# A hybrid recurrent trunk on one core: the key turn by heads in another PSUM bank, two additions as one, new orders on four engines

## The chip, the core and the metric

The kernel runs on one core of one Trainium2 chip. The metric is the device time of one execution in microseconds; the time of a kernel is the median of its executions. The profiler records one further execution, and every row of a trace quoted here comes from that one. TensorE has a matmul part (PE) and a weight-load part (PEld) in the profile; DVE is VectorE, ACT is ScalarE, POOL is GpSimd, SP issues most DMAs.

## What is computed

Two layers over 1,024 prompt frames and 64 sample frames of 1,024 channels, in fp32. Layer 0 is an RG-LRU block and a convolutional FFN, layer 1 is RWKV-7 time mixing and a second convolutional FFN. The change lies wholly in the time mixing of layer 1, whose recurrence for each of 16 heads is

```
sa = einsum('bhij,bhj->bhi', s, aa_t)
s  = s * w_t + sa * bb_t + v_t * k_t
y  = einsum('bhij,bhj->bhi', s, r_t)
```

## The kernel before

**The stage.** The 1,088 frames are cut into 17 chunks of 64, and the recurrence is solved chunk by chunk: inside a chunk the coupling of the frames is a triangular 64x64 matrix whose inverse is built by six doublings, and between chunks only a 64x64 state is handed on. Two heads share the 128 partitions (a pair), so there are eight pairs. Each pair is cut into three batches of 6, 6 and 5 chunks; 24 such batches are the jobs. The program runs intervals numbered -3 to 24. In interval `job` TensorE works on three jobs at once: it finishes `job` (transfer matrices, states, outputs), inverts the matrices of `job+1`, and forms the products of `job+2`; ScalarE and VectorE already prepare keys of `job+3` and normalise the outputs of `job-1`. There is no loop on the chip: each engine's program is written out by a Python function `interval(job)` that calls small functions in a fixed order by hand, and engines meet only in semaphores (`wait_ge` on a counter that another engine's instruction raises). The order of calls is therefore the order of the queue of each engine.

**TensorE, `interval` from L1481.** Almost every product is a 64x64 tile: head 0 uses partitions 0 to 63, head 1 the others, and an output half of PSUM is chosen too, so that four quarters of the array can work side by side. `forward(k)` and `turned(k)` are the doublings (from one half into the other half); `solve`, `move`, `lower`, `link_state`, `link_out` and the column sums (`means`, `variances`, `key_squares`, `bonus_sums`) stay in their half; `spread` and `value_turn` cross over. `fresh_out` and `fresh_state` use all 128 rows. `key_turn` transposes two 64x64 blocks per chunk and head, as 64x128 tiles, for both heads into banks 3 and 4. The order before ends with

```
key_turn()
link_state(4)
link_out(4)
turned_alone(5)
link_out(5)
link_state(5)
lowers_and_spreading()
```

`lowers_and_spreading` interleaves `lower(i)` (the raw triangular matrices of `job+2`) with `spread(i)`. The next interval starts with `means()` and `turned_alone(0)`; the latter waits for `near()` on VectorE (L2185), a predicated copy into FIRST of what `lower` left in banks 3 and 4.

**What waits on what.** `link_state(i)` multiplies the state by the transfer matrix PT and `link_out(i)` by the reading matrix RT; both are additions of VectorE (`transfer`, `reading`) onto what `move` left in PSUM: PT is that plus the identity, RT that plus slot 1 of AR. AR has two slots of 64 columns per chunk. `state(i)` on VectorE scales each new state and releases the next link. `products(g)` fill banks 3 and 4 in groups of four chunks, `masked(g)` on VectorE empties them into G. `value_turn` transposes the values into bank 7, ScalarE's `values()` empties it (two instructions, counter k_vt), and `spread` later uses bank 7, emptied by `spread_out` (k_rae). ScalarE's `turned(k)` copies the result of doubling k-1 from bank 5 to MT, VectorE's `mask(k)` that of the forward doubling from bank 6 to B; `forward(k)` and `turned(k)` on TensorE wait for both. `keys()` on ScalarE (L997) empties the key turn into G with one instruction. ScalarE uses Ln in `group_ln` and `norm_ln`, Exp in `decay_in`, `growth`, `group_exp` and `norm_exp`; everything else there is Copy, Identity or Square.

**In the trace** all TensorE products of the stage stand on L1503 (the helper `mul`) except the key turn (L1683); ScalarE stands on L509, VectorE's additions on L1815, GpSimd on L1188. Names are out<-moving,stationary: `PS<-G,FIRST` is turned(0), `PS<-FIRST,G` forward(0), `PS<-RA,MT` solve, `PS<-IST,VV` value_turn, `PS<-B,MT` forward, `PS<-MT,B` turned, `PS<-G,W` move, `PS<-G,UV` fresh_out, `PS<-UV,G` fresh_state (128 rows) or spread (64 rows), `PS<-AR,BK` products, `PS<-IST,BK` key_turn, `PS<-BK,AR` lower, `PS<-SS,PT` link_state, `PS<-RT,SS` link_out, `PS<-Y,CO` means, `PS<-X,CO` key_squares or bonus_sums. An fp32 product is two loads and two matmuls; the transposes of the key turn are one each.

Of the kernel before, what the change touches and what calls it, by code (L numbers as in the profile page):

```python
# [166 lines left out]
def build(nc, io):  # L167
    ctx = ExitStack()
    with ctx:
# [41 lines left out]
        AR = at("AR", [NCH, 2, CHUNK], o); o += NCH * 512  # L211
# [5 lines left out]
        RT = at("RT", [6, CHUNK], o); o += BW * 4  # L217
        PT = at("PT", [6, CHUNK], o); o += BW * 4
        B = [at(f"B{s}", [6, CHUNK], o + BW * 4 * s) for s in range(2)]; o += 2 * BW * 4
        FIRST = at("FIRST", [6, CHUNK], o); o += BW * 4  # L220
# [26 lines left out]
        SIN = at("SIN", [CHUNK], o); o += 256  # L247
        assert o <= c_at, (o, c_at)
# [5 lines left out]
        def sum_parts(m):  # L254
# [13 lines left out]
            k_ra k_rae k_w k_we k_sae k_rp k_rt k_pp k_q k_ch k_s k_y k_ys  # L268
# [234 lines left out]
        def _(act):  # L503
# [360 lines left out]
            def interval(job):  # L864
# [146 lines left out]

                scaled_key()
                turned_removal()
                key_square()
                key_factor()
                turned(1)
                decay_in()
# [16 lines left out]
                values()  # L1034
# [4 lines left out]
                keys()  # L1039
                outputs_y()  # L1040
                norm_exp()
# [41 lines left out]
        def _(pool):  # L1083
# [106 lines left out]
            def interval(job):  # L1190
# [69 lines left out]
                receptance()  # L1260
                grown_key()
                grown_taken()
                if job == JOBS:
                    pool.wait_ge(*t.at("k_pp", JOBS))
                    w_lo()
# [14 lines left out]
        def _(pe):  # L1280
# [200 lines left out]
            def interval(job):  # L1481
# [111 lines left out]
                def link_state(i):  # L1593

                    c = a + i
                    if not has_s or c >= z or c == 0:
                        return
                    link_ready(c)
                    if i == 0:
                        held(("k_pp", job + 1))  # L1600
                    for h in range(HEADS):
                        mul(tile(0, h, i), PT[HALF[h], i, :], source(c)[HALF[h], :], "k_ch", False)

                def link_out(i):

                    c = a + i
                    if not has_s or c >= z or c == 0:
                        return
                    link_ready(c)
                    if i == 0:  # L1610
                        held(("k_rt", job + 1))
                    for h in range(HEADS):
                        mul(tile(1, h, i), source(c)[HALF[h], :], RT[HALF[h], i, :], "k_y" if c == z - 1 else None, False)

# [34 lines left out]
                def products(g):  # L1649

                    if not has_p:
                        return
                    ga, gz = groups(pb, 4)[g]
                    if g == 0:
                        held(("k_bk", q + 1), ("k_bkh", q + 1), ("k_bk1", q + 1), ("k_arr", q + 1), ("k_ar", q + 1),
                             *([("k_rt", job + 1), ("k_pp", job + 1)] if has_s else [("k_nm", inv + 1), ("k_ra0", inv + 1)] if has_l else []))
                    else:
                        held(("k_gm", 2 * q + 1))
                    for i in range(ga, gz):
                        for s in range(2):  # L1660
                            for h in range(HEADS):
                                mul(tile(3 + h, (h + s) % 2, i - ga, P), BK[HALF[h], i, s if h == 0 else 2 - s, :],
                                    AR[HALF[h], i, :, :].rearrange("p s c -> p (s c)"), "k_g" if i == gz - 1 else None)

                def value_turn():

                    if not has_p:
                        return
                    pe.wait_ge(*t.next(f"dma_in{pb}", 10 if pb == NB - 1 else 5))
                    held(("k_rae", max(inv, 0)))  # L1670
                    for i in range(pa, pz):
                        for h in range(HEADS):
                            mul(tile(7, 1 - h, i - pa), VV[HALF[h], i * CHUNK:(i + 1) * CHUNK], IST[HALF[h], :],
                                "k_tv" if i == pz - 1 else None)

                def key_turn():

                    if not has_p:
                        return
                    held(("k_gm", 2 * q + 2))  # L1680
                    for i in range(pa, pz):
                        for h in range(HEADS):
                            mm = pe.transpose(PS[:, 3 + h, (i - pa) * CHUNK:(i - pa + 1) * CHUNK],  # L1683
                                              BK[HALF[h], i, h:h + 2, :].rearrange("p s c -> p (s c)"), IST[HALF[h], :])
                            if i == pz - 1:
                                mm.then_inc(*t.made("k_tb"))

                def lower_begin():

                    if has_p:  # L1690
                        held(("k_bkt", q + 1), ("k_eye", 1))
# [8 lines left out]
                def spread_begin():  # L1700

                    if has_l:
                        held(("k_rae", inv), ("k_vt", 2 * min(q, JOBS - 1) + 2))
# [16 lines left out]
                def forward_1_and_variances():  # L1720
# [7 lines left out]
                def turned_1_and_moves():  # L1728

                    turned_begin(1)  # L1730
                    moves_begin()
                    for i in range(6):
                        turned(1, i)
                        move(i)

                def forward_4_and_bonus_sums():

                    forward_begin(4)
                    for i in range(6):
                        if i == 3:  # L1740
                            bonus_sums()
                        forward(4, i)

                def lowers_and_spreading():

                    lower_begin()
                    spread_begin()
                    for i in range(6):
                        lower(i)
                        spread(i)  # L1750

                def forward_alone(k):

                    forward_begin(k)
                    for i in range(6):
                        forward(k, i)

# [10 lines left out]
                forward_1_and_variances()  # L1768
# [24 lines left out]
                link_out(5)  # L1793
                link_state(5)
                lowers_and_spreading()
# [3 lines left out]
            for name, n_ in (("k_gln", JOBS), ("k_s", KT * NCH), ("k_ys", JOBS), ("k_rt", JOBS), ("k_pp", JOBS)):  # L1799
# [9 lines left out]
        def _(dve):  # L1809
# [338 lines left out]
            def interval(job):  # L2148
# [105 lines left out]
                def transfer():  # L2254

                    if has_s:
                        dve.wait_ge(*t.at("k_rp", 2 * job + 2))
                        tt(PT[:, 0:z - a, :], pair(z - a, 1), wide(IST[:, :], z - a), ALU.add, "k_pp", own=False)

                def reading():  # L2260

                    if has_s:
                        dve.wait_ge(*t.at("k_rp", 2 * job + 2))
                        tt(RT[:, 0:z - a, :], pair(z - a, 0), AR[:, a:z, 1, :], ALU.add, "k_rt", own=False)

# [21 lines left out]
                near()  # L2287
                scan()
                centred()
                mask(1)  # L2290
                mask(2)
                removal()
                key()
                grown_half()
                transfer()
                reading()
                floor()
                mask(3)
                state(0)
                weighted()  # L2300
                masked(0)
                mask(4)
                state(1)
                state(2)
                masked(1)
                state(3)
                mask(5)
                state(4)
                bonus()
                state(5)  # L2310
# [156 lines left out]
```

## Time and profile before

| | us |
|---|---|
| median of 3 executions (lowest to highest) | 3098.05 (3096.76 to 3098.19) |
| the profiled execution | 3098.73 |
| its span, first to last instruction | 3096.9 |
| PE busy / PEld busy in the span | 2966.1 / 2870.8 |
| DVE / ACT / POOL busy | 1755.0 / 1022.1 / 939.2 |

The 1.8 us between the profiled execution's time and its span lie around the program. The stage that the change touches reaches from about 1640 to 2096 us of the span. An engine's busy time is a union of its instructions; a PE that is always busy can still have only two of its four quarters at work.

### The profile page before, as it was taken

The numbers are of one execution on the slowest core, as the hardware profiler recorded it, in microseconds if no ns is written. First come the engines' busy times: TensorE is split into PE (matmuls) and PEld (weight loads), VectorE is DVE, ScalarE is ACT, GpSimd is POOL, SyncE is SP. The second block draws the span as 40 slices with busy tenths as digits, with TensorE's granted clock in tenths as the row PEclk, the third lists the DMA queues.
The fourth block names the chain that finished last, engine by engine and source line by source line (L and its number), as shares of the span: only waits on it lengthen the run. The fifth ranks groups of instructions, "written<-read, shape, count | busy, mean of one in ns | idle before, by whom it ended". The sixth has DMA issues, their size and how long they took to land.

```text
span 3096.9 us, 63576 instructions
## 1 busy us (share of the span) xinstructions
PE 2966.1 (96%) x27602; PEld 2870.8 (93%) x27602; DVE 1755.0 (57%) x1813; ACT 1022.1 (33%) x1281; POOL 939.2 (30%) x525
## 2 busy tenths in 40 slices
PE   8999999999999999879998999998999999999998
PEld 7899999999999998879997878888999999999997
DVE  7765766555556567612114666663565555656557
ACT  6533411111111112543325778773311111111113
POOL 1322232322222224313223555542232222222231
PEclk9999999999999999999999999998999999999999
DMA  3111111111111111052232223222111111111112
GB/s 109 46 45 41 36 49 42 42 48 42 48 42 48 42 43 34 23 228 85 91 109 89 74 76 88 74 58 87 42 42 48 42 48 42 48 42 42 48 42 72
DMA packets 88671, 185.46 MB, mean 60 GB/s; under 512 B 29024, under 2 KB 53088, under 8 KB 88416
## 3 DMA queue, kind: packets, MB, share of 16 engines
q1 hardware_dynamic: 81504, 154.73, 16.3%
q10 hardware_dynamic: 6912, 26.84, 2.1%
q8 instruction: 219, 3.59, 0.5%
q14 instruction: 36, 0.29, 0.0%
HBM read 145.01 MB, written 36.53 MB: 59 GB/s over the span
## 4 chain that ended last, share of the span: by engine, by line
PE 81%; DVE 13%; ACT 4%; issue 1%; POOL 1%; DMA 0%; DVEq 0%; SPq 0%; ACTq 0%; POOLq 0%
PE PS L1293 65%; PE PS L1503 11%; DVE T L1815 3%; DVE X L1815 2%; DVE T L1830 2%; PE PS L1429 2%; ACT T L509 1%; ACT L509 1%; DVE HL L1825 1%; PE PS L1383 1%; DVE T L1825 1%; PE PS L1345 1%; DVE T L1820 1%; DVE T L1957 1%; DVE X L1825 1%
## 5 line engine op out<-in xcount | busy, mean ns | idle before, releaser
L1090 POOL TENSOR_TENSOR WL<-RAW,WH 128x1024 fp32r<-128x1024 f32 x204 | 494.9, 2426 | 1397.1 <-ACT WH L509 1393.5
L1293 PE MATMUL PS<-HH,WH 128*128 128x364 f32 x3456 | 772.2, 332 | 33.7 <-DVE HL L1815 13.1
L1293 PE MATMUL PS<-HH,WL 128*128 128x364 f32 x3456 | 768.1, 331 | 0.0
L1293 PE MATMUL PS<-HL,WH 128*128 128x364 f32 x3456 | 765.4, 330 | 0.0
L1293 PEld LDWEIGHTS PS<-HH,WH 128*128 128x128 f32 x3456 | 601.8, 189 | 42.5 <-issue 15.3
L1293 PEld LDWEIGHTS PS<-HH,WL 128*128 128x128 f32 x3456 | 606.7, 189 | 0.0
L1293 PEld LDWEIGHTS PS<-HL,WH 128*128 128x128 f32 x3456 | 603.7, 189 | 0.0
L509 ACT ACTIVATE WH<-RAW 128x1024 fp32r<-128x1024 f32 x204 | 216.6, 1062 | 826.5 <-PE PS L1293 810.3
L1815 DVE TENSOR_TENSOR T<-PS,T 128x1092 f32<-128x1092 f32 x110 | 142.5, 1296 | 551.8 <-PE PS L1293 535.4
L1815 DVE TENSOR_TENSOR X<-PS,X 128x1092 f32<-128x1092 f32 (+2 forms) x240 | 292.8, 1220 | 235.0 <-PE PS L1293 216.6
L1293 PE MATMUL PS<-PH,WH 128*128 128x364 f32 x1248 | 278.4, 331 | 10.1 <-DVE X L1815 5.2
L1293 PE MATMUL PS<-PL,WH 128*128 128x364 f32 x1248 | 277.1, 330 | 0.0
L1293 PE MATMUL PS<-PH,WL 128*128 128x364 f32 x1248 | 276.8, 330 | 0.0
L1090 POOL TENSOR_TENSOR PL<-T,PH 128x1092 fp32r<-128x1092 f32 x56 | 142.7, 2549 | 433.2 <-ACT PH L509 433.2
L1825 DVE SCALAR_TENSOR_TENSOR T<-T,FP 128x1092 f32<-128x1092 f32 x192 | 264.4, 1377 | 6.8
L1293 PEld LDWEIGHTS PS<-PH,WH 128*128 128x128 f32 x1248 | 215.3, 189 | 18.7 <-DVE X L1815 15.6
L509 ACT ACTIVATE PH<-T 128x1092 fp32r<-128x1092 f32 x56 | 62.6, 1118 | 482.6 <-DVE T L1815 482.5
L1293 PEld LDWEIGHTS PS<-PH,WL 128*128 128x128 f32 x1248 | 218.6, 189 | 0.0
L1293 PEld LDWEIGHTS PS<-PL,WH 128*128 128x128 f32 x1248 | 217.3, 189 | 0.0
L1830 DVE COPY T<-FP 128x2 f32<-128x2 f32 x96 | 206.8, 2154 | 3.3
L509 ACT ACTIVATE T<-T 128x1092 f32<-128x1092 f32 (+2 forms) x61 | 67.3, 1103 | 307.4 <-DVE T L1825 307.2
L1815 DVE TENSOR_TENSOR T<-T 128x1092 f32<-128x1092 f32 (+2 forms) x113 | 152.8, 1352 | 14.5 <-ACT T L509 6.3
(186 smaller groups left out, 3252.3 us busy)
## 6 DMA issues: line engine op xcount, KB each, us to landing
RAW<-weights SPq DMA_DIRECT2D x204, 512.0 KB, 3.6
scratch<-T ACTq DMA_DIRECT2D x31, 546.0 KB, 3.0
scratch<-SR ACTq DMA_DIRECT2D x14, 546.0 KB, 2.9
X<-xT SPq DMA_DIRECT2D x8, 546.0 KB, 7.8
T<-scratch_m SPq DMA_DIRECT2D x8, 512.0 KB, 3.8
KK<-scratch SPq DMA_DIRECT2D x16, 192.0 KB, 2.9
LW<-scratch SPq DMA_DIRECT2D x16, 192.0 KB, 2.6
AA<-scratch SPq DMA_DIRECT2D x16, 192.0 KB, 3.3
```

The costliest lines, as they stand in the source:

```text
L509: act.activation(out, in_, func, bias=bias, scale=scale).then_inc(*t.made(event, n))
L1090: pool.tensor_tensor(out, full, hi, ALU.subtract).then_inc(*t.made(event))
L1293: mm = pe.matmul(acc[:, j, :], a, b[:, j * CW:(j + 1) * CW], start=(i == 0 and q == 0), stop=(i == len(blocks) - 1 and q == 2))
L1345: mm = pe.matmul(ACC[(m + q) % 2][:, j, :], GW[f % 2][:, q, :], U[f % 2][:, j * CW:(j + 1) * CW], start=True, stop=True)
L1383: mm = pe.matmul(ACC[m % 2][:, j, :], wt[:, c, :], p[:, r, j * CW:(j + 1) * CW], start=(k == 0 and q == 0), stop=(k == 1 and q == 2))
L1429: mm = pe.matmul(acc[:, j, :], w, x[:, k, j * CW + c:(j + 1) * CW + c], start=(k == 0 and i == 0), stop=(k == KT - 1 and i == 5))
L1503: mm = pe.matmul(out, lhsT, rhs, start=first, stop=True, skip_group_check=True)
L1815: dve.tensor_tensor(out, a, b, op).then_inc(*t.made(event, n))
L1820: dve.tensor_scalar(out, a, s1, s2, op1, op2).then_inc(*t.made(event))
L1825: dve.scalar_tensor_tensor(out=out, in0=a, scalar=s, in1=b, op0=op1, op1=op2).then_inc(*t.made(event, n))
L1830: dve.tensor_copy(out, a).then_inc(*t.made(event))
L1957: dve.tensor_tensor_scan(LS[f % 2], LR, LS[f % 2], 0.0, ALU.mult, ALU.add).then_inc(*t.made("post"))
```

## The change

It does six things, all in the time-mixing stage:

1. `key_turn()` becomes `key_turn(h)`: one head at a time, both into bank 7. Head 0 stands behind `turned(2)` and ahead of `products(0)` and waits for k_vt (the values have left bank 7); head 1 stands behind `link_state(4)` and waits until ScalarE has emptied head 0. `keys(h)` on ScalarE is likewise two instructions. `lower` then waits for `masked(1)`, not for `keys`; `value_turn` waits for the second `keys` in the first intervals, `spread` for it always.
2. `transfer` and `reading` become one addition of 128 x (chunks x 128) columns into RP, with a third slot of AR that holds the identity; the slot is filled once, in job 0, by one copy on VectorE. Links of both kinds wait for this one addition (k_pp).
3. TensorE's order: `turned(5)` is interleaved with `lower`, `spread` follows alone; `key_squares` stands in the middle of `turned(2)`; `bonus_sums` stands alone behind `link_state(2)`; `move(i)` is issued ahead of `turned(1, i)`; `link_out(0)` comes right behind `fresh_state`, ahead of `forward(2)`, and the other links move by a block or two.
4. ScalarE's order: `turned_removal` first; `key_square` moves from the head of the interval to behind `turned(2)`; `decay_in` behind `solved_values`; `turned(2)` ahead of `group_ln`; `values` ahead of `turned(3)`; `norm_exp` from the end to behind `turned(4)`.
5. VectorE's order: `centred` ahead of `scan`, `key` between `mask(1)` and `mask(2)`, `floor` behind `state(0)`, the states about one place earlier.
6. GpSimd's `receptance` goes behind `grown_taken`. FIRST moves to another place in SBUF.

```diff
-                def keys():
+                def keys(h):
                     if has_p:
-                        act.wait_ge(*t.next("k_tb", 2))
-                        run(G[:, pa:pz, :, 2 * CHUNK:].rearrange("p n h c -> p h n c"),
-                            PS[:, 3:5, 0:(pz - pa) * CHUNK].rearrange("p h (n c) -> p h n c", c=CHUNK), ACT.Copy, "k_bkt", own=False)
+                        act.wait_ge(*t.next("k_tb"))
+                        run(G[:, pa:pz, h, 2 * CHUNK:], bank(7, pz - pa), ACT.Copy, "k_bkt", own=False)
...
-                scaled_key()
                 turned_removal()
-                key_square()
+                scaled_key()
                 key_factor()
                 turned(1)
-                decay_in()
                 centred_square()
                 solved_values()
+                decay_in()
                 solved_keys()
                 growth()
+                turned(2)
+                key_square()
                 last_spill()
                 group_ln()
-                turned(2)
+                values()
                 turned(3)
                 norm_ln()
                 group_exp()
                 turned(4)
-                values()
+                norm_exp()
+                keys(0)
                 affine()
                 turned(5)
-                keys()
+                keys(1)
                 outputs_y()
-                norm_exp()
                 spread_out()
...
-                def key_turn():
+                def key_turn(h):
-                    held(("k_gm", 2 * q + 2))
+                    if h == 0:
+                        held(("k_bk", q + 1), ("k_bkh", q + 1), ("k_bk1", q + 1), ("k_vt", 2 * q + 2))
+                    else:
+                        held(("k_bkt", 2 * q + 1))
                     for i in range(pa, pz):
-                        for h in range(HEADS):
-                            mm = pe.transpose(PS[:, 3 + h, (i - pa) * CHUNK:(i - pa + 1) * CHUNK],
+                        mm = pe.transpose(PS[:, 7, (i - pa) * CHUNK:(i - pa + 1) * CHUNK],
...
                 means()
                 turned_alone(0)
                 forward_0_and_solve()
                 value_turn()
                 variances_and_forward_1()
                 fresh_out()
-                turned_1_and_moves()
+                moves_and_turned_1()
                 fresh_state()
-                key_squares()
+                link_out(0)
                 forward_alone(2)
-                turned_alone(2)
                 link_state(0)
+                turned_2_and_key_squares()
+                key_turn(0)
+                link_state(1)
                 products(0)
-                link_out(0)
                 forward_alone(3)
+                link_out(1)
                 turned_alone(3)
-                link_state(1)
-                link_out(1)
+                link_state(2)
+                bonus_sums()
+                link_out(2)
                 products(1)
-                link_state(2)
-                forward_4_and_bonus_sums()
-                link_out(2)
-                turned_alone(4)
                 link_state(3)
                 link_out(3)
-                key_turn()
+                forward_alone(4)
+                turned_alone(4)
                 link_state(4)
+                key_turn(1)
                 link_out(4)
-                turned_alone(5)
+                link_state(5)
                 link_out(5)
-                link_state(5)
-                lowers_and_spreading()
+                turned_5_and_lowers()
+                spread_alone()
...
-                def transfer():
-                        tt(PT[:, 0:z - a, :], pair(z - a, 1), wide(IST[:, :], z - a), ALU.add, "k_pp", own=False)
-                def reading():
-                        tt(RT[:, 0:z - a, :], pair(z - a, 0), AR[:, a:z, 1, :], ALU.add, "k_rt", own=False)
+                def transfer_and_reading():
+                        if job == 0:
+                            copy(AR[:, :, 2, :], IST[:, :].unsqueeze(1).to_broadcast([P, NCH, CHUNK]), "k_unit", own=False)
+                            dve.wait_ge(*t.at("k_unit", 1))
+                        tt(RP[:, 0:z - a, :, :], PAIR[:, 0:(z - a) * P].rearrange("p (n s c) -> p n s c", s=2, c=CHUNK),
+                           AR[:, a:z, 1:3, :], ALU.add, "k_pp", own=False)
```

## Rows read from the trace of the kernel before

**Rows 1.** Busy time by engine in intervals 1 to 20, with TensorE's granted clock.
```profile
1692.78:2050.51 357.73, 336.98 (x10470) 294.08 (x10462) 242.04 (x494) 280.40 (x542) 203.83 (x199) 1.00 0.27 75
```
**Rows 2.** Instructions that write FIRST: one predicated copy for each job.
```profile
L2192 DVE COPY_PREDICATED FIRST<-LV,PS x24: 517/587/596, 1660.2 to 2067.8; 128x384 f32<-128x384 int32 x16, 128x320 f32<-128x320 int32 x8
```
**Rows 3.** Who waited for whom in intervals 1 to 20: us, times, longest.
```profile
PEld PS L1503 <- issue: 23.9, 64, 1.7
...
PEld PS L1503 <- DVE FIRST L2192: 14.2, 20, 0.7
```
**Rows 4.** Weight loads in order of time, interval 10: start, us, loads merged.
```profile
1858.42 0.17 PEld L1503 LDWEIGHTS PS<-FIRST,G 64*64 64x64 f32 x2 [0.43 <-issue]
...
1859.40 0.20 PEld L1503 LDWEIGHTS PS<-IST,VV 64*64 64x64 f32 x4
...
1862.65 0.19 PEld L1503 LDWEIGHTS PS<-MT,B 64*64 64x64 f32 x4
...
1863.61 0.78 PEld L1503 LDWEIGHTS PS<-UV,G 128*64 128x64 f32 x24 [0.17 <-issue]
...
1865.87 0.89 PEld L1503 LDWEIGHTS PS<-AR,BK 64*64 64x64 f32 x32
...
1869.30 0.14 PEld L1503 LDWEIGHTS PS<-X,CO 64*64 64x64 f32 x2
...
1870.64 0.45 PEld L1683 LDWEIGHTS PS<-IST,BK 64*128 64x128 f32 x12
1871.16 0.19 PEld L1503 LDWEIGHTS PS<-SS,PT 64*64 64x64 f32 x4
...
1871.43 0.60 PEld L1503 LDWEIGHTS PS<-MT,B 64*64 64x64 f32 x18
...
1872.16 0.14 PEld L1503 LDWEIGHTS PS<-BK,AR 64*64 64x64 f32 x2
...
1874.41 0.78 PEld L1503 LDWEIGHTS PS<-G,FIRST 64*64 64x64 f32 x24 [0.75 <-DVE FIRST L2192]
1875.10 0.16 PEld L1503 LDWEIGHTS PS<-FIRST,G 64*64 64x64 f32 x2
```
**Rows 5.** Matmuls in order of time: end of interval 9, then key_squares in interval 10.
```profile
1853.92 0.74 PE L1503 MATMUL PS<-MT,B 64*64 64x64 f32 x18
...
1855.58 0.27 PE L1503 MATMUL PS<-BK,AR 64*64 64x128 f32 x1 [0.47 <-issue]
...
1864.46 0.54 PE L1503 MATMUL PS<-X,CO 64*64 64x384 f32 x2
...
1864.83 0.49 PE L1503 MATMUL PS<-X,CO 64*64 64x384 f32 x2
```
**Rows 6.** VectorE in order of time, interval 10.
```profile
1863.75 0.56 DVE L1815 TENSOR_TENSOR PT<-PS,IST 128x384 f32<-128x384 f32 x1 [0.27 <-PE PS L1503]
...
1867.12 1.23 DVE L1815 TENSOR_TENSOR G<-PS,CO 128x1024 f32<-128x1024 f32 x1
...
1873.76 0.59 DVE L2192 COPY_PREDICATED FIRST<-LV,PS 128x384 f32<-128x384 int32 x1 [0.61 <-PE PS L1503]
```
**Rows 7.** ScalarE in order of time, interval 10.
```profile
1862.18 1.28 ACT L509 ACT_TABLE_LOAD   x1
1863.48 0.49 ACT L509 ACTIVATE Q<-PS 128x384 f32<-128x384 f32 x1
1863.87 0.43 ACT L509 ACTIVATE MT<-PS 128x320 f32<-128x320 f32 x1
...
1869.00 1.00 ACT L509 ACTIVATE UV<-PS 64x384 f32<-64x384 f32 x2
```
**Rows 8.** ScalarE in order of time, interval -2: norm_exp's table load.
```profile
1657.68 0.81 ACT L509 ACTIVATE G<-PS 128x768 f32<-128x768 f32 x1 [3.45 <-PE PS L1683]
1658.51 1.28 ACT L509 ACT_TABLE_LOAD   x1
```
**Rows 9.** The copy of the identity into a slot of BK, once, ahead of the stage.
```profile
L1830 DVE COPY BK<-IST x1: 757/757/757, 1641.4 to 1641.4; 128x1088 f32<-128x1088 f32 x1
```

More of the change, by code:

```diff
@@ L216, in build @@
         W = at("W", [6, CHUNK], o); o += BW * 4
-        RT = at("RT", [6, CHUNK], o); o += BW * 4
-        PT = at("PT", [6, CHUNK], o); o += BW * 4
+        RP = at("RP", [6, 2, CHUNK], o); o += 2 * BW * 4
         B = [at(f"B{s}", [6, CHUNK], o + BW * 4 * s) for s in range(2)]; o += 2 * BW * 4
-        FIRST = at("FIRST", [6, CHUNK], o); o += BW * 4
         assert o <= p_at
@@ L247, in build @@
         SIN = at("SIN", [CHUNK], o); o += 256
+        FIRST = at("FIRST", [6, CHUNK], o); o += BW * 4
         assert o <= c_at, (o, c_at)
@@ L1010, in outputs_y @@
                         run(Y[:, a:z, :], bank(1, z - a), ACT.Copy, "k_ys", own=False)
+                turned_removal()
                 scaled_key()
-                turned_removal()
-                key_square()
                 key_factor()
                 turned(1)
-                decay_in()
                 centred_square()
@@ L1259, in interval @@
                 taken_key()
-                receptance()
                 grown_key()
                 grown_taken()
+                receptance()
                 if job == JOBS:
@@ L1610, in link_out @@
                     if i == 0:
-                        held(("k_rt", job + 1))
+                        held(("k_pp", job + 1))
                     for h in range(HEADS):
-                        mul(tile(1, h, i), source(c)[HALF[h], :], RT[HALF[h], i, :], "k_y" if c == z - 1 else None, False)
+                        mul(tile(1, h, i), source(c)[HALF[h], :], RP[HALF[h], i, 0, :], "k_y" if c == z - 1 else None, False)
                 def forward_begin(k):
@@ L1669, in value_turn @@
                     pe.wait_ge(*t.next(f"dma_in{pb}", 10 if pb == NB - 1 else 5))
-                    held(("k_rae", max(inv, 0)))
+                    held(("k_rae", inv) if inv > 0 else ("k_bkt", 2 * q))
                     for i in range(pa, pz):
@@ L1702, in spread_begin @@
                     if has_l:
-                        held(("k_rae", inv), ("k_vt", 2 * min(q, JOBS - 1) + 2))
+                        held(("k_rae", inv), ("k_vt", 2 * inv + 2), ("k_bkt", 2 * min(q, JOBS - 1) + 2))
                 def spread(i):
@@ L1726, in forward_1_and_variances, with moves_and_turned_1, turned_2_and_key_squares, turned_5_and_lowers @@
                         forward(1, i)
-                def turned_1_and_moves():
+                def moves_and_turned_1():
+                    moves_begin()
                     turned_begin(1)
-                    moves_begin()
                     for i in range(6):
+                        move(i)
                         turned(1, i)
-                        move(i)
-                def forward_4_and_bonus_sums():
-                    forward_begin(4)
+                def turned_2_and_key_squares():
+                    turned_begin(2)
                     for i in range(6):
                         if i == 3:
-                            bonus_sums()
-                        forward(4, i)
-                def lowers_and_spreading():
+                            key_squares()
+                        turned(2, i)
+                def turned_5_and_lowers():
+                    turned_begin(5)
                     lower_begin()
-                    spread_begin()
                     for i in range(6):
+                        turned(5, i)
                         lower(i)
-                        spread(i)
                 def forward_alone(k):
@@ L1756, in forward_alone, with spread_alone @@
                         forward(k, i)
+                def spread_alone():
+                    spread_begin()
+                    for i in range(6):
+                        spread(i)
                 def turned_alone(k):
@@ L2287, in interval @@
                 near()
+                centred()
                 scan()
-                centred()
                 mask(1)
+                key()
                 mask(2)
                 removal()
-                key()
                 grown_half()
-                transfer()
-                reading()
-                floor()
+                transfer_and_reading()
                 mask(3)
                 state(0)
+                floor()
+                state(1)
                 weighted()
                 masked(0)
+                state(2)
                 mask(4)
-                state(1)
-                state(2)
+                state(3)
                 masked(1)
-                state(3)
                 mask(5)
                 state(4)
+                state(5)
                 bonus()
-                state(5)
                 inverse()
```

26 lines of the change are left out of this document (12 added, 14 removed).

## The prediction, made before the changed kernel was run

> **What bounds the kernel now.** I read the busy times of the stage first. In intervals 1 to 20 TensorE is busy 337.0 of 357.7 us at a granted clock of 1.00, that is 2.4 GHz, while VectorE, ScalarE and GpSimd stand at 242, 280 and 204 [rows 1]. So TensorE's queue sets the stage; the others count only where it waits for them. The predicated copies into FIRST give the pace: 24 of them from 1660.2 to 2067.8, so 407.6 / 23 = 17.7 us for an interval [rows 2]. 0.2% of the whole time is 6.2 us, about what a measurement can tell from no change; over the 21 intervals that carry all work it is 0.3 us for one. The list of waits names the largest single releaser, FIRST: 14.2 us in 20 waits, 0.7 each; 23.9 us more have no releaser that the profile shows, and I leave these as they are [rows 3]. Last I read the weight loads of one interval in order and cut it at four points: from turned(5) to the next forward(0), to fresh_state, to products(0), to turned(5) again [rows 4]. One reading matters for all that follows: blocks that stay in their half and blocks that cross over run side by side. forward(0) with solve, 44 loads of both kinds, let the next block in after 0.98 us (1858.42 to 1859.40), hardly longer than one kind alone needs (turned(0) to forward(0), 0.69) [rows 4].
>
> **Part 1: turned(5) to forward(0), a gain of 0.9.** Now this takes 3.67 (1871.43 to 1875.10) [rows 4], and at the end of interval 9 it took 4.50 less a stall of 0.47, so 4.03 [rows 4, 5]; mean 3.85. turned(5) runs alone (0.73 to lower), then lower with spread, then TensorE waits for FIRST. After the change turned(5), which crosses over, runs beside lower, which does not. near starts 1.60 behind lower's start (1872.16 to 1873.76) and takes 0.59 [rows 4, 6]; turned(0) follows 2.25 behind lower's start and forward(0) 0.69 later [rows 4]. Now counted from turned(5) itself that is 2.94. In the meantime spread runs alone, then means, from 0.98 on, so they cost nothing as long as FIRST is late. VectorE must put the inverse ahead of near: turned(5) beside lower ends about 1.1 behind its start, the addition takes some 0.55, done at 1.65, so near is not held by more than 0.05. On ScalarE turned_removal no longer stands behind another activation, so the 0.43 ahead of forward(0) at 1858.42 [rows 4] should not come back. Bounds: 0.7 (the smaller of the two readings) to 1.1.
>
> **Part 2: forward(0) to fresh_state, nothing.** decay_in now stands between the solved values and the solved keys, which puts move up to 0.4 later if ScalarE is the bound there; fresh_out with its 24 loads of 128 rows (as fresh_state, 0.85 to the next block [rows 4, 5]) runs in that time, so I take 0 and keep 0.4. key on VectorE is an addition that fits the time in which it waits for forward(1). move ahead of turned(1) changes no sum, only turned(1)'s end, by 0.1.
>
> **Part 3: fresh_state to products(0), a loss of 1.5.** Now 2.26 (1863.61 to 1865.87) [rows 4]. After the change key_turn(0) stands in it, and two chains lead to it, told on interval 10's clock.
>
> TensorE's own: fresh_state ends its issue at 1864.46 [rows 5]. link_out(0) then needs RP, the one addition. Its price is not in the trace; PT's 128x384 takes 0.56, the masking of 128x1024 takes 1.23 [rows 6]. Those are the bounds; between them in proportion to the columns 768 take 0.96. So two additions of 0.56 become one of 0.96, but the first user waits for all of it. It starts where PT's does, 1863.75, and is there at 1864.76: a wait of 0.3 (none in each third interval, whose first chunk has no link). forward(2) takes 0.66, half of turned(2) 0.33, then key_squares 0.86 (1864.46 to 1864.83 plus 0.49) [rows 5]. The transposes use 64x128 tiles, across both halves, so they can't start before the sums are through: 1864.8 + 0.66 + 0.33 + 0.86 = 1866.65.
>
> ScalarE's: turned(1)'s last loads stand at 1862.65 plus 0.19 [rows 4]; with one matmul of 0.27 [rows 5], the 0.1 above and a semaphore its result is free at about 1863.2. Then turned(2), key_square, the table load, group_ln, and the two instructions of values stand in one queue. With 0.43, 0.49, 1.28, 0.49 and 1.00 [rows 7], less 0.1 where one activation overlaps the next (1863.48 plus 0.49 against 1863.87 [rows 7]), that is 3.5: k_vt at 1866.7. Now the load lies in the time in which ScalarE waits for turned(1) (1862.18 to 1863.46 [rows 7]); after the change it can't, if the load goes where its function stands. Interval -2 shows that it does: ScalarE waited 3.45 us ahead of the copy of the keys and only then loaded the table for the Exp behind it [rows 8].
>
> Both chains end at 1866.7. The key turn of one head costs what that of both costs now, since the two strips run side by side: 0.52 to the next block (1870.64 to 1871.16) [rows 4]; half of that is the lower bound. With link_state(1) at 0.1 products(0) stands at 1867.3, 3.7 behind fresh_state: plus 1.45. Bounds: plus 1.0 (half a turn, no wait for the sums) to plus 1.8.
>
> **Part 4: products(0) to turned(5), a gain of 0.1.** Now 5.56 [rows 4]. The second half of the key turn stays where the whole one was, at the same price. bonus_sums now lies within forward(4) (1869.30 [rows 4]); alone it takes two passes of 0.37 (1864.46 to 1864.83 [rows 5]), 0.74. But it stands ahead of products(1), which waits for masked(0), 1.23 long until 1868.35 [rows 6], so about 0.6 of it covers a wait that is there anyway. link_out(0) has left (0.1), and the states come a place earlier. keys(0) on ScalarE has forward(4) and turned(4) to hide behind; if that cover failed, key_turn(1) would wait 0.5. I take minus 0.1, bounds minus 0.8 (bonus hidden and all waits for masks and states gone) and plus 0.7 (bonus all exposed).
>
> **Once.** The identity slot is a copy of 1,088 columns in job 0, 0.76 by its like [rows 9], on VectorE ahead of RP: 0.8. receptance behind grown_taken is due only at products(0), which is later now: 0. No DMA is added or moved; SP's loads wait for products and the bonus, both with room.
>
> **The sum.** -0.9 + 0 + 1.45 - 0.1 = +0.45 for an interval; 21 times that is 9.5, with the copy 10.3. Against the profiled execution (span 3096.9, 3098.73 in all) that is 3109.0; that execution lies 0.7 above the median, so the forecast is 3108, slower by 0.3%.
>
> **A rule weighed.** Each interval switches tables twice; a load takes 1.28 and the next activation starts 1.30 behind the load's start (1862.18 to 1863.48) [rows 7]. The Trainium skill, "ScalarE: Activation LUTs", section "What ACT_TABLE_LOAD costs", counts 1283 ns for the load and about 1380 ns more for a drain with each switch. The row has the load and no drain. By the page, part 3 would be longer by 1.38 and the sum would stand at 39 us; by the row it stays at 10.
>
> **Rivals.** (a) Faster: part 4 is where it would come from. If bonus_sums runs beside blocks that cross over, as it does within forward(4) now, and the earlier states take the waits away, part 4 gives 0.7; with the front of part 1 at 0.9 and part 3 at 1.1 because the sums don't hold the transposes, an interval is 0.5 shorter: 3098 - 10 = 3088. For it speaks that TensorE's list of waits is long [rows 3]; against it that bonus_sums and the links behind it use the same halves. It decides at products(0) to turned(5): under 4.9. Chance 0.26. (b) Nothing: part 3 at its lower end, 1.0, and the rest as above, sum 0.0: 3099; chance 0.23. (c) Slower by more: the outputs' way (group_exp, normed, affine, with_bonus, then the units by GpSimd) starts later, since group_ln stands behind turned(2); if the units are 0.5 late for turned(0), 10 us come on top: 3119; chance 0.09. (d) The switch on ScalarE costs another load's length, 1.28, on part 3's chain: 27 us on top, 3135. The page's drain would act so; the row speaks against it. Chance 0.02.
>
> **Chances.** The forecast has 0.40. Slower by over 0.2%: 0.40 + 0.09 + 0.02 = 0.51; within 0.2%: 0.23; faster: 0.26. The range takes in (a), (b) and (c): from 3086 (a's time with 0.1 more of part 1) to 3125 (parts 3 and 4 each 0.35 above the forecast, 15 us, and 2 us of stalls); the forecast's own is 3104 to 3122.
>
> **What would show it.** Right: PE waits for FIRST shrink and turned(5) to forward(0) reads 2.9; a table load stands between key_square and group_ln; key_turn(0) waits for k_vt or the sums, and products(0) stands 3.7 behind fresh_state; products(0) to turned(5) 5.4. Wrong: products(0) less than 3.2 behind fresh_state, or products(0) to turned(5) under 5.

## The result and the profile after

The changed kernel takes 3122.72 us (3119.57 to 3123.78, 4 executions) against 3098.12 us of the kernel before on the same chip: 1.0075 times as long, 95% interval 1.0062 to 1.0088. The profiled execution took 3123.38, its span is 3121.6, that is 24.7 more than before.

The busy times of intervals 1 to 20 (stretch, its length, PE, PEld, DVE, ACT, POOL busy with their instructions, granted clock, DMA share, GB/s):

```profile
1693.78:2071.91 378.13, 347.03 (x10467) 298.17 (x10465) 261.88 (x474) 288.88 (x560) 203.16 (x198) 1.00 0.26 71
```

Against [rows 1] the stretch is 20.4 longer at the same clock of 1.00, and the counts of loads differ by 3 in over 10,000, so TensorE has no more work. Of the 20.4 the weight-load part spends 16.3 idle (63.7 before, 80.0 after); the other 4.1 are busy time, a union, so the same loads lie less side by side. The stretch starts 1.0 later. The list of its waits in that stretch (us, times, longest):

```profile
PEld PS L1502 <- issue: 37.9, 102, 1.5
PEld PS L1502 <- DVE FIRST L2200: 13.3, 19, 0.9
PEld PS L1684 <- issue: 10.5, 19, 0.7
```

Line 1684 is the key turn: it waits 10.5 us, where the whole key turn waited 0.2 before, and 14 us are new on the other line that has no releaser named [rows 3]. The waits for FIRST have hardly changed. The weight loads of interval 10 in order of time (L1502 in place of L1503, RP in place of PT and RT), the same cut points as in [rows 4]:

```profile
1862.40 0.17 PEld L1502 LDWEIGHTS PS<-MT,B 64*64 64x64 f32 x2
...
1864.94 0.66 PEld L1502 LDWEIGHTS PS<-G,FIRST 64*64 64x64 f32 x20 [0.89 <-DVE FIRST L2200]
1865.58 0.17 PEld L1502 LDWEIGHTS PS<-FIRST,G 64*64 64x64 f32 x2
...
1870.05 0.20 PEld L1502 LDWEIGHTS PS<-MT,B 64*64 64x64 f32 x4
...
1870.79 0.78 PEld L1502 LDWEIGHTS PS<-UV,G 128*64 128x64 f32 x24 [0.17 <-issue]
1872.29 0.22 PEld L1502 LDWEIGHTS PS<-RP,SS 64*64 64x64 f32 x4 [0.71 <-issue]
...
1872.99 0.46 PEld L1502 LDWEIGHTS PS<-MT,B 64*64 64x64 f32 x12
1873.52 0.17 PEld L1502 LDWEIGHTS PS<-X,CO 64*64 64x64 f32 x2
...
1874.54 0.45 PEld L1684 LDWEIGHTS PS<-IST,BK 64*128 64x128 f32 x6 [0.67 <-issue]
1875.05 0.14 PEld L1502 LDWEIGHTS PS<-SS,RP 64*64 64x64 f32 x2
1875.08 0.14 PEld L1502 LDWEIGHTS PS<-AR,BK 64*64 64x64 f32 x2
...
1880.46 0.16 PEld L1502 LDWEIGHTS PS<-MT,B 64*64 64x64 f32 x2
```

In this interval the four parts read 3.18, 5.21, 4.29 and 5.38. One interval is a sample (5 or 6 chunks, a first link or none), so the table takes the mean over intervals 2 to 21, each worked out from the start of the first weight load of the named blocks, for every kernel of this study:

| us for one interval | turned(5) to forward(0) | to fresh_state | to products(0) | to turned(5) | sum |
|---|---|---|---|---|---|
| before | 3.92 | 5.34 | 2.38 | 6.20 | 17.84 |
| after | 3.26 | 5.38 | 4.43 | 5.86 | 18.93 |
| load_back | 3.24 | 5.45 | 3.68 | 5.93 | 18.30 |
| pool_second | 3.25 | 5.31 | 4.40 | 5.83 | 18.79 |
| both | 3.25 | 5.26 | 3.39 | 5.85 | 17.75 |
| tail_undone | 3.47 | 5.28 | 4.42 | 5.81 | 18.98 |
| merged_alone | 3.88 | 5.35 | 2.29 | 6.20 | 17.72 |
| sums_early | 3.18 | 5.33 | 3.66 | 5.90 | 18.07 |
| bonus_in | 3.24 | 5.46 | 3.41 | 5.88 | 17.99 |
| all_four | 3.28 | 5.44 | 3.68 | 5.90 | 18.30 |
| square_back | 3.25 | 5.48 | 3.38 | 5.90 | 18.01 |
| turn_later | 3.20 | 5.35 | 3.22 | 6.48 | 18.25 |

After less before: -0.66 + 0.04 + 2.05 - 0.34 = +1.09; 21 intervals make 22.9, with the 1.0 ahead of interval 1 23.9 of the 24.7. The whole loss lies between fresh_state and products(0); the first and the fourth part gain.

What stands there, ScalarE first, in order of time:

```profile
1870.75 0.44 ACT L508 ACTIVATE MT<-PS 128x320 f32<-128x320 f32 x1 [1.05 <-PE PS L1502]
1871.09 0.52 ACT L508 ACTIVATE X<-X 128x384 f32<-128x384 f32 x1
1871.62 1.28 ACT L508 ACT_TABLE_LOAD   x1
1872.92 0.49 ACT L508 ACTIVATE Q<-PS 128x384 f32<-128x384 f32 x1
1873.43 0.99 ACT L508 ACTIVATE UV<-PS 64x384 f32<-64x384 f32 x2
```

These are turned(2), key_square, the table load, group_ln (Q<-PS) and values (UV). group_ln reads the bank of the column sums; it ends at 1873.41, and key_squares, the next writer of that bank, loads at 1873.52 in the middle of turned(2). values ends at 1874.42, the key turn begins at 1874.54. Interval 10 is no exception: over intervals 2 to 21 the sums load 0.11 or 0.12 behind the end of group_ln in 18 of the 19 that have them, also where no first link waits for RP, and the key turn loads 0.11 or 0.12 behind the end of values in 18 of 20. VectorE and then GpSimd in the same interval:

```profile
1869.80 1.38 DVE L1823 TENSOR_TENSOR BK<-X,Z 64x384 f32<-64x384 f32 x1 [0.24 <-ACT Z L508]
1871.21 0.96 DVE L1823 TENSOR_TENSOR RP<-PS,AR 128x768 f32<-128x768 f32 x1
```

```profile
1869.78 0.99 POOL L1187 TENSOR_TENSOR BK<-KK,Z 128x384 f32<-128x384 f32 x1 [2.39 <-ACT Z L508]
```

VectorE's grown_half (BK<-X,Z) and GpSimd's product are released by the same activation (growth), GpSimd starts 0.02 earlier, and grown_half takes 1.38. Before, GpSimd's product was released by VectorE's key (KK), in all 20 intervals, and started 0.12 behind grown_half in interval 10 (1863.04 against 1862.92); key now stands earlier. The list of waits, before and then after:

```profile
POOL BK L1188 <- DVE KK L1815: 41.6, 20, 2.4
```

```profile
POOL BK L1187 <- ACT Z L508: 46.7, 20, 5.2
```

All 24 of grown_half, before and then after (ns, lowest/median/highest):

```profile
L1815 DVE TENSOR_TENSOR BK<-X,Z x24: 487/554/556, 1650.5 to 2056.8; 64x384 f32<-64x384 f32 x16, 64x320 f32<-64x320 f32 x8
```

```profile
L1823 DVE TENSOR_TENSOR BK<-X,Z x24: 1041/1242/1385, 1649.9 to 2077.9; 64x384 f32<-64x384 f32 x16, 64x320 f32<-64x320 f32 x8
```

So RP starts 0.42 behind fresh_state where PT started 0.14 behind it [rows 4, 6], and link_out(0) waits 0.71 for it.

### The profile page after: what moved, and what is told of

It is laid out like the page before. It is cut to its first block, busy times and chain, and to the rows that moved or that the text cites. A ratio compares the mean times of both kernels' runs of the same rounds, so it can differ in the third digit from the quotient of the medians.

```text
span 3121.6 us, 63627 instructions
## 1 busy us (share of the span) xinstructions
PE 2982.0 (96%) x27602; PEld 2879.2 (92%) x27602; DVE 1776.8 (57%) x1790; ACT 1032.5 (33%) x1305; POOL 941.6 (30%) x525
## 4 chain that ended last, share of the span: by engine, by line
PE 79%; DVE 13%; ACT 6%; issue 1%; DMA 1%; POOL 1%; DVEq 0%; SPq 0%; ACTq 0%; POOLq 0%
PE PS L1292 65%; PE PS L1502 10%; DVE T L1823 3%; DVE X L1823 2%; DVE T L1838 2%; PE PS L1428 2%; ACT T L508 2%; ACT L508 2%; DVE HL L1833 1%; PE PS L1684 1%; DVE T L1833 1%; ACT UV L508 1%; PE PS L1344 1%; PE PS L1382 1%; DVE T L1828 1%
```

## The experiments

Ten kernels ran; each ratio is to the kernel before, measured beside it on the same chip, with its 95% interval. The first three separate ScalarE's order from the collision.

**load_back.** The changed kernel with group_ln ahead of turned(2) on ScalarE:

```diff
-                turned(2)
-                key_square()
                 last_spill()
                 group_ln()
+                turned(2)
+                key_square()
                 values()
```

> The changed kernel with group_ln (and the single last spill) ahead of turned(2) on ScalarE, so that the table load lies again in the time in which ScalarE waits for turned(1). Changed kernel: 3122.7, fresh_state to products(0) 4.4. Theory A (the load ahead of group_ln delays both k_vt and the bank that key_squares waits for, and key_turn(0) waits for both): fresh_state to products(0) falls to about 3.8, key_squares no longer waits in those intervals that have no link to chunk 0, time 3106 to 3113; the rest stays, because link_out(0) still waits for the addition into RP. Theory B (two more changes of tile shape and the drains around key_turn(0) are the loss): less than 4 us, 3119 to 3123.

Measured: 3104.61, 1.0018 [1.0008, 1.0028] of before. ScalarE in order of time, an interval of this kernel whose fresh_state begins at 1862.62:

```profile
1861.54 1.28 ACT L508 ACT_TABLE_LOAD   x1
1862.83 0.49 ACT L508 ACTIVATE Q<-PS 128x384 f32<-128x384 f32 x1
1863.22 0.43 ACT L508 ACTIVATE MT<-PS 128x320 f32<-128x320 f32 x1
1863.53 0.53 ACT L508 ACTIVATE X<-X 128x384 f32<-128x384 f32 x1
1864.08 0.99 ACT L508 ACTIVATE UV<-PS 64x384 f32<-64x384 f32 x2
```

The load again lies in the time in which ScalarE waits for turned(1), as in [rows 7]; values ends 2.45 behind fresh_state instead of 3.63, and the third part falls by 0.75. That is theory A, with a time a little under its range; the larger share of the loss is this order.

**pool_second.** The changed kernel with a wait that puts GpSimd behind VectorE:

```diff
                         pool.wait_ge(*t.at("k_ez1", job + 3))
                         pool.wait_ge(*t.next("k_k2"))
+                        pool.wait_ge(*t.at("k_bkh", job + 3))
```

> The changed kernel with one wait more: GpSimd's grown_key starts only behind VectorE's grown_half. In the changed kernel both are released by the same activation (growth), GpSimd starts first, and grown_half takes 1.24 us (0.55 in the kernel before). Theory A (the two hold each other up when they run together, and who starts first is spared): grown_half back to 0.55, the addition into RP 0.4 to 0.6 earlier, link_out(0) 0.4 earlier; the time alone moves little, 0 to 6 us less (3117 to 3123), since key_turn(0) still waits for ScalarE. Theory B (grown_half is slow for another reason, such as the new place of its operands): it stays at 1.2 and the time rises by up to 3 us because receptance is later.

Measured: 3116.59, 1.0065 [1.0048, 1.0081], an interval that still holds the 1.0075 of the changed kernel. The instructions that write BK in this kernel:

```profile
L1824 DVE TENSOR_TENSOR BK<-X,Z x24: 489/555/556, 1646.4 to 2071.5; 64x384 f32<-64x384 f32 x16, 64x320 f32<-64x320 f32 x8
L1187 POOL TENSOR_TENSOR BK<-KK,Z x24: 857/1001/1281, 1647.1 to 2072.2; 128x384 f32<-128x384 f32 x16, 128x320 f32<-128x320 f32 x8
```

The collision is gone, yet the third part stays at 4.40: key_squares and the key turn still wait for ScalarE, which is later than RP.

**both.** The two edits together.

> Both edits together. Theory A: both chains to key_turn(0) shorten, fresh_state to products(0) 3.4 to 3.6 (4.4 in the changed kernel, 2.3 before), time 3102 to 3107, so that the two explain two thirds to four fifths of the 24.6 us. Theory B (drains of the key turn): no better than 3115.

Measured: 3100.8, 1.0007 [0.9996, 1.0018]: no difference to before that can be told. The third part is 3.39, 1.04 less than in the changed kernel, where the single edits gave 0.75 and 0.03. So the two chains stand side by side: ScalarE's hides the late RP, and only when it is shortened does RP's 0.3 show. Nearly the whole net loss is these two, more than the expectation gave them. The third part still stands 1.01 above the kernel before, 0.5 of it the half of the key turn that now stands there; the first part (0.67 less) and the fourth (0.35 less) pay for that.

**tail_undone.** The changed kernel with turned(5) alone and lower interleaved with spread, as before:

```diff
-                turned_5_and_lowers()
-                spread_alone()
+                turned_alone(5)
+                lowers_and_spreading()
```

> The changed kernel with turned(5) alone and lower interleaved with spread again, nothing else. The front of the interval, turned(5) to forward(0), went from 3.9 to 3.25 with the change. If the pairing of turned(5) with lower gave that: 3.9 again, 13 to 15 us more, 3135 to 3138. If it came from keys no longer standing ahead of lower (the bank that lower needs): 3.25 to 3.4 and at most 4 us more.

Measured: 3122.39, 1.0079 [1.0062, 1.0096]. The front grows only from 3.26 to 3.47, nearer the second branch of the expectation than the 3.9 of the first, and the time doesn't move. Of the front's gain of 0.66 (3.92 to 3.26) 0.45 remains without the new pairing. Cut at turned(0), the means over the same intervals show where it lies:

| us | turned(5) to turned(0) | turned(0) to forward(0) |
|---|---|---|
| before | 3.01 | 0.92 |
| tail_undone | 2.77 | 0.70 |
| after | 2.49 | 0.77 |

The second column is ScalarE's turned_removal, for which forward(0) with solve waits. Before, it stood behind the scaled key; now it stands first. Interval 10 before, then after (turned_removal is RA<-PS):

```profile
1857.27 0.61 ACT L509 ACTIVATE X<-KK,PP 128x384 f32<-128x384 f32 x1
1857.78 0.43 ACT L509 ACTIVATE RA<-PS 128x320 f32<-128x320 f32 x1
```

```profile
1864.93 0.44 ACT L508 ACTIVATE RA<-PS 128x320 f32<-128x320 f32 x1 [0.16 <-DVE FIRST L2200]
```

forward(0) follows 0.21 behind its end in both (1858.42, 1865.58). The first column gains 0.23, much of it because the links of a sixth chunk now stand ahead of turned(5) and not between it and lower: in most intervals that have them lower begins 0.73 or 0.76 behind turned(5) before, and 0.51 to 0.56 in tail_undone. That keys no longer stands ahead of lower, the other cause that the expectation named, can carry little: in an interval without those links lower begins 0.58 behind turned(5) before and 0.56 in tail_undone. None of the three was tried by itself.

**merged_alone.** The kernel before with the one addition, the third slot of AR and FIRST's new place, all orders as before:

```diff
-                transfer()
-                reading()
+                transfer_and_reading()
```

> The kernel before with the one addition into RP (third slot of AR, FIRST at its new place) and nothing else of the change. One addition of 0.96 in place of two of 0.56; link_state(0) waits for 0.96 and not 0.56, but key_squares, forward(2) and turned(2) lie ahead of it. Theory: no part of the 24.6 us, 3097 to 3101, with 0.8 for the copy of the identity once. Rival (the addition itself, read from three slots, holds up the links): link_state(0) waits, 3 to 8 us more.

Measured: 3101.77, 1.0005 [0.9993, 1.0016]; no part of the loss.

The next three start from **both** and try to gain more.

**sums_early.** key_squares right behind fresh_state:

```diff
                 fresh_state()
+                key_squares()
                 link_out(0)
...
-                turned_2_and_key_squares()
+                turned_alone(2)
```

> The changed kernel with group_ln ahead of turned(2) and GpSimd behind grown_half (3100.8 together), and besides with key_squares right behind fresh_state, as in the kernel before, so that the 64x128 tiles of key_turn(0) no longer wait for the sums to drain. Theory A (the drain of the sums is what key_turn(0) waits for in that kernel: 0.8 from key_squares to key_turn): fresh_state to products(0) from 3.4 to 2.9 or 3.0, 8 to 11 us less, 3090 to 3093. Theory B (k_vt binds just behind): at most 3 us less.

Measured: 3107.05, 1.0028 [1.0018, 1.0038], slower than the kernel both, whose 95% interval ends where this one begins. The weight load of key_squares in one interval:

```profile
1864.12 0.19 PEld L1503 LDWEIGHTS PS<-X,CO 64*64 64x64 f32 x4 [0.71 <-ACT X L508]
```

The sums stand at the head of TensorE's queue and wait for their squares: key_square is behind turned(2) on ScalarE, and all links and forward(2) wait with them, 12.1 us in 20 waits from 1700 to 2050 us. That step of the expectation was wrong.

**square_back.** sums_early with key_square moved back to the head of ScalarE's interval:

```diff
                 scaled_key()
+                key_square()
                 key_factor()
...
                 turned(2)
-                key_square()
```

> The kernel with the early sums, with key_square on ScalarE moved back to the head of the interval, behind scaled_key, where it stood before the change. Theory (the early sums lost because key_squares stood at the head of TensorE's queue and waited 0.71 us for the squares that ScalarE forms only behind turned(2)): the wait for ACT X goes, fresh_state to products(0) falls from 3.66 us to about 3.0, the time to 3092 to 3099, faster than the kernel with both repairs (3100.8). Rival (the sums themselves, 0.9 us by halves that the links also use, are the cost wherever they stand on their own): no better than with the squares late, 3105 to 3109. Second rival (0.5 us of activation at the head of the interval holds the copies that turned(0) and forward(0) need): the wait goes, but turned(5) to forward(0) grows by 0.3 and the time stays at 3100 to 3105.

Measured: 3103.93, 1.0018 [1.001, 1.0027], not told apart from sums_early. The waits of this kernel from 1700 to 2050 us of its span (us, times, longest):

```profile
PEld PS L1503 <- ACT UV L508: 6.1, 19, 0.5
...
PEld PS L1503 <- ACT W L508: 4.2, 18, 0.3
```

The wait for X is gone and the third part falls to 3.38, but those for the solved values (UV) and for W, 1.6 and 1.1 in the same stretch of the kernel both, are now 6.1 and 4.2: the second part grows from 5.26 to 5.48. The theory holds for the wait, not for the time; the price was paid in the second part, a place the second rival didn't name.

**bonus_in.** bonus_sums within forward(4) again:

```diff
                 link_state(2)
-                bonus_sums()
                 link_out(2)
...
-                forward_alone(4)
+                forward_4_and_bonus_sums()
```

> The changed kernel with group_ln ahead of turned(2) and GpSimd behind grown_half (3100.8 together), and besides with bonus_sums within forward(4), as in the kernel before. Bonus_sums to link_out(2) takes 0.36 to 0.4 there. If that is exposed: 7 to 9 us less, 3092 to 3094. If it covers the wait of products(1) for masked(0), as the prediction had it for 0.6 of 0.74: 0 to 3 us less.

Measured: 3104.63, 1.0018 [1.0009, 1.0028]. That is not told apart from the kernel both. The fourth part is 5.88 against 5.85: alone, the sums cover a wait that TensorE has anyway. Without them there it waits for the masks of G instead, 2.8 us in 9 waits; the list of the kernel both has none for them.

**all_four.** sums_early and bonus_in together.

> All four edits of the changed kernel: group_ln ahead of turned(2), GpSimd behind grown_half, key_squares behind fresh_state, bonus_sums within forward(4). If the two further gains add up: 3082 to 3088, faster than the kernel before by 0.3 to 0.5%. If one wait takes the place of the other: 3090 to 3096.

Measured: 3109.25, 1.0029 [1.0017, 1.004]; the parts are near those of sums_early and bonus_in, and nothing is gained from the pair. Both branches of the expectation, 3082 to 3096, missed.

**turn_later.** The kernel both, with the first half of the key turn behind forward(3):

```diff
-                key_turn(0)
                 link_state(1)
                 products(0)
                 forward_alone(3)
+                key_turn(0)
```

> The kernel with both repairs, with key_turn(0) moved behind forward(3). Theory (what is left of the loss in fresh_state to products(0) is the half of the key turn, 0.5 us to the next block, and a short wait for the values in front of it): that stretch falls from 3.39 us to 2.6 to 2.8, products(0) to turned(5) grows by 0.5 for the block, and the wait of 0.3 is saved: 3094 to 3099. Rival (the place of the half does not matter, the next wait takes over, masked(0) of VectorE ahead of products(1) or link_state): the first stretch falls, the second grows by as much or more, 3099 to 3106.

Measured: 3109.35, 1.0035 [1.0022, 1.0048]; the rival in kind, above its range. Weight loads of one interval of this kernel:

```profile
1866.11 0.20 PEld L1503 LDWEIGHTS PS<-SS,RP 64*64 64x64 f32 x4 [0.34 <-DVE SS L1829]
...
1868.05 0.26 PEld L1685 LDWEIGHTS PS<-IST,BK 64*128 64x128 f32 x3
1868.76 0.26 PEld L1685 LDWEIGHTS PS<-IST,BK 64*128 64x128 f32 x3 [0.45 <-issue]
```

Without the turn ahead of it link_state(1) waits for its state, 5.7 us in 19 such waits from 1700 to 2050 us, so the third part falls by 0.17 only; the fourth, which now holds the half turn, grows by 0.63. The stall of 0.45 in the middle of this turn is the only one in that stretch, so it does not explain the 0.63; why it stalls there is not shown. None of these versions beats the kernel before.

## Why the prediction came out as it did

**The bound** was read rightly: TensorE's queue sets the stage, its loads are as many as before, and the loss is mostly waiting. Slower by 0.75% came where slower by 0.3% was forecast; +1.09 for an interval against +0.45. The parts missed by +0.24, +0.04, +0.60 and -0.24, so the first and the fourth cancel, which is luck. 3122.72 lies above the forecast's own 3104 to 3122 and within the wide range, whose upper end took parts 3 and 4 to be each 0.35 worse; part 3 alone was 0.60 worse and part 4 was better.

**Part 1, a gain of 0.66 where 0.9 stood.** The step that missed is "turned(5) beside lower ends about 1.1 behind its start". VectorE in interval 10 of the changed kernel:

```profile
1863.91 0.56 DVE L1823 TENSOR_TENSOR MT<-PS,IST 128x384 f32<-128x384 f32 x1 [0.63 <-PE PS L1502]
1864.39 0.50 DVE L2200 COPY_PREDICATED FIRST<-LV,PS 128x320 f32<-128x320 int32 x1
```

The inverse starts 1.51 behind turned(5)'s 1862.40, and near comes right behind it: turned(0) follows 2.54 behind turned(5) in this interval and 2.49 in the mean, not 2.25. The prediction held near free of the inverse but for 0.05; here it is the inverse that holds it, and so in 13 of 20 intervals: near starts 1.89 to 1.95 behind lower's start in them and 1.61 in the other 7. The pairing is the smaller cause: without it 0.45 of the 0.66 stays (tail_undone). About half of that is turned_removal, whose 0.43 the prediction rightly said would not come back. That the waits for FIRST would shrink didn't come true: 13.3 us against 14.2.

**Part 2** was forecast at nothing and is 0.04, so no cost of decay_in's new place shows in the sum. But the step that key on VectorE "fits the time in which it waits for forward(1)" looked at key's own time alone; what key's result releases comes under part 3.

**Part 3, a loss of 2.05 where 1.45 stood: the step that failed.** Its mechanism was right: the table load stands between key_square and group_ln, values behind it, and the key turn waits for them. The term that was mis-sized is ScalarE's chain. The result of turned(1) was put 0.4 ahead of fresh_state and is 0.04 ahead in interval 10 (1870.75 against 1870.79): turned(1)'s last loads stand 0.74 ahead of fresh_state, not 0.86 (1870.05), and the activation starts 0.50 behind their end, not 0.26. The queue behind it takes 3.67 instead of 3.5. So the values are out 3.63 behind fresh_state, not 3.1, which is 0.54 of the 0.6 by which products(0) comes later there (4.29 against 3.7).

Two more terms were wrong but lie hidden behind that chain in the changed kernel. TensorE's own chain was taken as free of ScalarE: but key_squares writes the bank that group_ln reads, so the sums waited for the table load too. And RP was said to start where PT does; the earlier key on VectorE put GpSimd's product on the same release as grown_half, and grown_half lost 0.7 to 0.8. Repairing that alone gave 0.03 (pool_second), and beside the repaired order 0.29 (both). The move of receptance on GpSimd need not have played a part: before, it was done at 1860.94, and GpSimd's product then waited 2.10 for key. Neither move was undone by itself.

The two prices that the trace of before did not show came out as estimated: RP 0.96, half a key turn 0.51 to the next block (1874.54 to 1875.05).

**Part 4** gave 0.34 where 0.1 stood; that bonus_sums covers a wait is borne out by bonus_in. In interval 10 it reads 5.38, against the 5.4 named.

**Once:** the identity slot took 1.31, not 0.76. It starts 0.42 behind a product of GpSimd (1682.98 against 1682.56); in the kernel both, where it starts 0.14 ahead of one (1683.66 against 1683.80), it takes 0.76. Interval 1 starts 1.0 later, but how much of that is this copy is not shown. Its row among VectorE's groups:

```profile
L1838 DVE COPY AR<-IST x1: 1309/1309/1309, 1683.0 to 1683.0; 128x1088 f32<-128x1088 f32 x1
```

**The rule weighed.** The load takes 1.28, it starts 0.01 behind the end of the activation ahead of it (1871.61), and the next activation starts 1.30 behind its start (1871.62 to 1872.92), now with a queue waiting behind it, so the row decides against the drain of about 1380 ns that the Trainium skill, "ScalarE: Activation LUTs", section "What ACT_TABLE_LOAD costs", counts. Rival (d) fell with it. Rival (a) fell because part 4 stayed far above 4.9. Rival (b) fell with part 3. Rival (c) didn't come: the waits for FIRST did not grow.

## What to carry to other kernels

When an instruction is moved to a later place in a queue, follow the memory that it reads as well as its result: the next writer of that bank waits for it (group_ln and key_squares), and so does whatever it drags along, here a table load that had lain in an idle time. When an instruction is moved earlier, look up what its result releases on other engines, and what that then runs beside (key, and with it GpSimd's product and grown_half). Where two late chains end at the same place, repairing the shorter one alone may show nothing; try both together before it is called harmless.

## What the hardware showed that was not expected

In these traces the price of VectorE beside GpSimd depends on who starts first. grown_half, 64x384 with both inputs in SBUF, takes 0.555 with GpSimd's product held behind it (pool_second) and had a median of 0.554 before, where it starts ahead of GpSimd; there GpSimd's first product took the longer time, and after the change the shorter one. Before, then after:

```profile
L1188 POOL TENSOR_TENSOR BK<-KK,Z x24: 1099/1304/1313, 1650.6 to 2056.9; 128x384 f32<-128x384 f32 x16, 128x320 f32<-128x320 f32 x8
```

```profile
L1187 POOL TENSOR_TENSOR BK<-KK,Z x24: 860/996/1383, 1649.4 to 2077.8; 128x384 f32<-128x384 f32 x16, 128x320 f32<-128x320 f32 x8
```

In interval 10 GpSimd's product runs to 1870.77, and grown_half, begun 0.02 behind it, ends at 1871.18, 0.41 later, so most of its 0.55 of work may have come when GpSimd's product was through; the rows show only the two ends. The Trainium skill, "SBUF — State Buffer", section "Who interferes with whom", says that a VectorE instruction with two SBUF inputs contends with GpSimd's reads and that "Issue order, not op shape, decides who blocks." By that rule the trace agrees: 1.24 for the median of the one that comes second, 0.55 for the same one coming first.
